# Squares added on VectorE before one sum on TensorE, and a normalisation moved ahead of a low part

### What does this kernel compute?

```python
def rmsnorm(x, g):
    xf = x.astype(jnp.float32)
    y = xf * lax.rsqrt(jnp.mean(xf * xf, axis=-1, keepdims=True) + EPS)
    return (y * g.astype(jnp.float32)).astype(x.dtype)

def mla_attention(cq, ckv, k_pe, cq_g, ckv_g, w_q_up, w_kv_up, q_g, k_g, cos, sin):
    q = (rmsnorm(cq, cq_g) @ w_q_up).reshape(B, L, MLA_HEADS, MLA_QK_DIM)
    kv = (rmsnorm(ckv, ckv_g) @ w_kv_up).reshape(B, L, MLA_HEADS, MLA_NOPE_DIM + MLA_V_DIM)
    k_nope, v = kv[..., :MLA_NOPE_DIM], kv[..., MLA_NOPE_DIM:]
    k = jnp.concatenate([k_nope, jnp.broadcast_to(k_pe[:, :, None, :], ...)], axis=-1)
    q = rmsnorm(q, q_g)
    k = rmsnorm(k, k_g)
    ...
h = h + mix @ w_out[l]
h = h + conv_glu(rmsnorm(h, ffn_norm_g[l]), ...)
```

### What does the change do?

It does three things. The latents' squares are added on VectorE (four blocks to one in a double and a single add; two blocks to one in a single add), a new semaphore `lat_added` tells TensorE, and TensorE sums one block each; the first sum moves from behind chunk 3 to behind chunk 5, ScalarE's inverse norm for it goes behind all high parts of that group, and one more high and low part goes ahead of the latents' own work. `add_squares`, used for the four blocks of every residual and of the first norm, adds in pairs. In step 1 of a head, `mla_normed` goes ahead of `low_part`.

```diff
--- before.py
+++ after.py
@@ -241,6 +241,7 @@
         x_ready = sem("x_ready")
         ss_ready, ss_sum, rs_ready = sem("ss_ready"), sem("ss_sum"), sem("rs_ready")
         lat_hi, lat_ready, lat_sum, lat_rs = sem("lat_hi"), sem("lat_ready"), sem("lat_sum"), sem("lat_rs")
+        lat_added = sem("lat_added")
 
         silu_in, silu_out = sem("silu_in"), sem("silu_out")
         act_hi, act_ready = sem("act_hi"), sem("act_ready")
@@ -584,13 +585,11 @@
                                    scale=vec[:, gain + k:gain + k + 1])
                 return act.activation(quad_b[:, 0:blocks, c0:L], quad_a[:, 0:blocks, c0:L], ACT.Square)
 
-            high_part(AT_CKV, 1)
+            high_parts(AT_CKV, 3, 1)
             act.wait_ge(cq_scaled, 1)
             latent(AT_CQ, 0, CQB, VEC["cq_g"], Q0).then_inc(lat_hi, 1)
-            high_parts(AT_CKV, 4, 2)
+            high_parts(AT_CKV, CD, 3)
             inv_rms(rs_a[:, Q0:L], aux[:, 3, Q0:L], CQB * P, lat_sum, 1, lat_rs)
-            for j in range(4, CD):
-                high_part(AT_CKV, j)
             high_parts(AT_QUP, 2)
             latent(AT_CKV, CQB, CKVB, VEC["ckv_g"], 0)
             act.activation(kpe_g, kpe, ACT.Copy, scale=vec[0:ROPE, VEC["k_rope_g"]:VEC["k_rope_g"] + 1])
@@ -838,11 +837,10 @@
                         .then_inc(bank_free, 1)
 
             def add_squares(n):
-                for ob in range(4):
-                    if ob:
-                        dve.drain()
-                    last = dve.tensor_tensor(ss[:, L - n:L], ss[:, L - n:L], quad_b[:, ob, 0:n], ALU.add)
-                return last
+                for half in (2, 1):
+                    dve.tensor_tensor(quad_b[:, 0:half, 0:n], quad_b[:, 0:half, 0:n], quad_b[:, half:2 * half, 0:n], ALU.add)
+                    dve.drain()
+                return dve.tensor_tensor(ss[:, L - n:L], ss[:, L - n:L], quad_b[:, 0, 0:n], ALU.add)
 
             def residual(at, b0, chunks, gain, cols, dst_cols, xh0, sq0, scale=None, first=0, ahead=False):
 
@@ -1001,14 +999,18 @@
                 last = dve.tensor_tensor(quad_a[:, ob, Q0:L], quad_a[:, ob, Q0:L], rstd[:, Q0:L], ALU.mult)
             last.then_inc(cq_scaled, 1)
             dve.memset(ss[:], 0.0)
-            low_part(AT_CKV, 1)
+            low_parts(AT_CKV, 3, 1)
             dve.wait_ge(lat_hi, 1)
             for k in range(CQB):
                 last = dve.scalar_tensor_tensor(latl[:, k, Q0:L], quad_a[:, k, Q0:L],
                                                 vec[:, VEC["cq_g"] + k:VEC["cq_g"] + k + 1],
                                                 lath[:, k, Q0:L].bitcast(F32), ALU.mult, ALU.subtract)
             last.then_inc(lat_ready, 1)
-            low_parts(AT_CKV, CD, 2)
+            low_part(AT_CKV, 3)
+            dve.tensor_tensor(quad_b[:, 0:2, Q0:L], quad_b[:, 0:2, Q0:L], quad_b[:, 2:4, Q0:L], ALU.add)
+            dve.drain()
+            dve.tensor_tensor(quad_b[:, 0, Q0:L], quad_b[:, 0, Q0:L], quad_b[:, 1, Q0:L], ALU.add).then_inc(lat_added, 1)
+            low_parts(AT_CKV, CD, 4)
             for k in range(CKVB):
                 wait_block(AT_CKV, CD, k)
                 dve.tensor_tensor(quad_a[:, k, :], acc[:, k, 0:L], rstd[:], ALU.mult).then_inc(bank_free, 1)
@@ -1030,6 +1032,8 @@
                 if g == 1:
                     dve.wait_ge(consts_landed, NCONST)
                     rotated(kpe, kpe_g)
+                if g == 2:
+                    dve.tensor_tensor(quad_b[:, 0, :], quad_b[:, 0, :], quad_b[:, 1, :], ALU.add).then_inc(lat_added, 1)
                 if g < 2:
                     times_rms(at, 2, lambda ob: qnope[:, 4 * g + ob, Q0:L], slice(Q0, L), rs_a)
                     continue
@@ -1076,8 +1080,8 @@
                     if na < 0:
                         rotated(sqr[:], qg[:])
                     evict_group()
+                    mla_normed(hd)
                     low_part(AT_QKV, j)
-                    mla_normed(hd)
                 elif step == 2:
                     if na == 0:
                         dve.wait_ge(dist_stored, 16)
@@ -1426,21 +1430,17 @@
             token_sums(sq_used, 4)
             for j in range(CD):
                 chunk(AT_CKV, j, CD, x1(xh), x1(xl), L, blocks=3)
-                if j == 3:
-                    pe.wait_ge(lat_hi, 1)
+                if j == 5:
+                    pe.wait_ge(lat_added, 1)
                     pe.wait_ge(rs_ready, 1)
-                    for k in range(CQB):
-                        last = pe.matmul(aux[:, 3, Q0:L], ones_s[:], quad_b[:, k, Q0:L], start=k == 0, stop=k == CQB - 1)
-                    last.then_inc(lat_sum, 1)
+                    pe.matmul(aux[:, 3, Q0:L], ones_s[:], quad_b[:, 0, Q0:L], start=True, stop=True).then_inc(lat_sum, 1)
             pe.wait_ge(lat_ready, 1)
             group(AT_QUP, 2, xtail(lath), xtail(latl), NQ)
             group(AT_QUP.past(2, 1), 2, xtail(lath), xtail(latl), NQ)
             group(AT_QUP.past(4, 2), 2, xtail(lath), xtail(latl), NQ)
-            pe.wait_ge(lat_hi, 2)
+            pe.wait_ge(lat_added, 2)
             pe.wait_ge(lat_rs, 1)
-            for k in range(CKVB):
-                last = pe.matmul(aux[:, 3, 0:L], ones_s[:], quad_b[:, k, :], start=k == 0, stop=k == CKVB - 1)
-            last.then_inc(lat_sum, 1)
+            pe.matmul(aux[:, 3, 0:L], ones_s[:], quad_b[:, 0, :], start=True, stop=True).then_inc(lat_sum, 1)
             pe.wait_ge(lat_ready, 2)
             for g in range(4):
                 group(AT_KVUP.past(g, g), 1, lambda kt: lath[:, CQB + kt, :], lambda kt: latl[:, CQB + kt, :], L)
```

### What did one profiled run look like?

The page is one execution under the profiler, slowest core; times in us unless marked ns, Lnnn a source line. Parts: engine busy times, 40 slices in busy tenths (PEclk is TensorE's granted clock), DMA queues, the critical chain, the costliest instruction groups (busy, mean ns, idle before and its releaser), DMA issues.

```text
span 2785.5 us, 58122 instructions
## 1 busy us (share of the span) xinstructions
PE 2769.1 (99%) x22890; PEld 2739.7 (98%) x22890; DVE 1651.7 (59%) x2215; ACT 1248.0 (45%) x1553; POOL 83.1 (3%) x123
## 2 busy tenths in 40 slices
PE   9999999999999999999999999999999999999998
PEld 9999999999999999999999999999999999999998
DVE  7667786666666454455555665555655555554444
ACT  6456654434343444433444554444443334444443
POOL 0000000000000000000111400000000000000000
PEclk9999999999999999999999999999999999999999
DMA  7433445555455555555554455555555555555555
GB/s 245 141 131 113 142 160 193 187 178 192 171 196 174 193 178 196 186 186 181 181 178 165 160 172 184 188 183 186 185 186 185 186 183 181 181 182 196 188 180 176
DMA packets 138876, 497.83 MB, mean 179 GB/s; under 512 B 16544, under 2 KB 17056, under 8 KB 138752
## 3 DMA queue, kind: packets, MB, share of 16 engines
q1 hardware_dynamic: 135728, 491.34, 51.5%
q0 software_dynamic: 3024, 4.66, 0.9%
HBM read 493.31 MB, written 2.62 MB: 178 GB/s over the span
## 4 chain that ended last, share of the span: by engine, by line
PE 97%; DVE 1%; ACT 1%; issue 0%; DMA 0%; DVEq 0%; ACTq 0%; SPq 0%
PE acc L1326 31%; PE acc L1328 31%; PE acc L1327 31%; DVE wlo L817 1%; PE aux L1379 1%; PE aux L1460 0%; PE aux L1462 0%; PE aux L1359 0%; ACT whi L461 0%; PE aux L1370 0%; PE aux L1468 0%; PE aux L1454 0%; PE aux L1385 0%; DMA raw<-in_wts 0%; PE aux L1575 0%
## 5 line engine op out<-in xcount | busy, mean ns | idle before, releaser
L817 DVE TENSOR_TENSOR wlo<-raw,whi 128x1024 fp32r<-128x1024 f32 x926 | 1121.5, 1228 | 810.8 <-ACT whi L461 807.3
L1326 PE MATMUL acc<-xh,whi 128*128 128x256 f32 (+3 forms) x4968 | 1411.0, 284 | 1.6 <-DVE wlo L817 1.0
L1328 PE MATMUL acc<-xh,wlo 128*128 128x256 f32 (+3 forms) x4968 | 1399.1, 282 | 0.0
L1327 PE MATMUL acc<-xl,whi 128*128 128x256 f32 (+3 forms) x4968 | 1396.3, 281 | 0.0
L461 ACT ACTIVATE whi<-raw 128x1024 fp32r<-128x1024 f32 x926 | 958.2, 1055 | 889.3 <-PE acc L1328 876.4
L1326 PEld LDWEIGHTS acc<-xh,whi 128*128 128x128 f32 (+1 forms) x4968 | 937.3, 189 | 7.4 <-issue 4.9
L1327 PEld LDWEIGHTS acc<-xl,whi 128*128 128x128 f32 (+1 forms) x4968 | 934.7, 188 | 0.4
L1328 PEld LDWEIGHTS acc<-xh,wlo 128*128 128x128 f32 (+1 forms) x4968 | 934.7, 188 | 0.0
L1326 PE MATMUL acc<-acth,whi 128*128 128x256 f32 x1408 | 395.6, 281 | 0.0
L1328 PE MATMUL acc<-acth,wlo 128*128 128x256 f32 x1408 | 395.6, 281 | 0.0
L1327 PE MATMUL acc<-actl,whi 128*128 128x256 f32 x1408 | 395.6, 281 | 0.0
(11 more groups left out here) (293 smaller groups left out, 2277.6 us busy)
## 6 DMA issues: line engine op xcount, KB each, us to landing
raw<-in_wts SPq DMA_DIRECT2D x928, 512.0 KB, 4.1
bias<-distances POOLq DMA_DIRECT2D x64, 32.0 KB, 3.4
bias<-in_na_bias POOLq DMA_DIRECT2D x8, 217.7 KB, 3.0
h<-in_hT SPq DMA_DIRECT2D x3, 544.0 KB, 4.5
out_T<-result SPq DMA_DIRECT2D x3, 384.0 KB, 2.8
h<-in_hT SPq DMA_DIRECT2D x2, 272.0 KB, 4.1
distances<-quads POOLq DMA_DIRECT2D x1, 512.0 KB, 12.5
out_T<-result SPq DMA_DIRECT2D x1, 512.0 KB, 2.7
```

Source lines behind the costliest of these rows:

```text
L817: dve.tensor_tensor(wlo[:, slot_of(at, j), :], raw[:, slot_of(at, j), :], whi[:, slot_of(at, j), :].bitcast(F32), ALU.subtract).then_inc(l ...
L1326: pe.matmul(dst, hi, x_hi(kt), start=kt == 0, stop=False)
L1327: pe.matmul(dst, hi, x_lo(kt), start=False, stop=False)
L1328: last = pe.matmul(dst, lo, x_hi(kt), start=False, stop=kt == chunks * per_chunk - 1)
```

### How fast was the old version?

| what | value |
|---|---|
| time, median of 3 runs | 2786.84 us (2786.68 to 2787.22) |
| profiled execution, its own time | 2787.14 us |
| its span in the trace | 2785.5 us |
| TensorE (PE) busy | 2769.1 us, 99% |
| VectorE (DVE) busy | 1651.7 us, 59% |
| ScalarE (ACT) busy | 1248.0 us, 45% |
| TensorE granted clock | 0.999 of full speed |
| chain that ended last | PE 97%, DVE 1%, ACT 1% |
| adds into `ss` (L844) | 76, median 426 ns |

### What was expected?

TensorE was taken to bound the kernel everywhere. Removed matmuls 1.3 + 0.5, waits 2.0 + 0.3 and added VectorE work 0 gave 4.1 us off 2786.84, so 2782.7 us, range 2781.2 to 2785.2.

### Did it help?

The changed kernel took 2780.64 us (median of 12 runs, 2779.83 to 2781.7) against 2786.76 us for the kernel before (12 runs, 2786.06 to 2788.02).

What follows compares the result with a forecast made beforehand.

Steps and rivals of the forecast that it cites:

- The removed matmuls: At the two latent sums, six of eight and two of four matmuls go: about 1.3 and 0.5 us off TensorE.
- The three adds that VectorE makes in their place: VectorE's three adds for the latents were put at 0: it idles there and the sums are needed only later.
- The waits before the scores: TensorE's waits shrink as maxima end earlier: 2.0 us in four MLA heads, 0.3 us in an early head awaiting qr.
- The step that failed: Four adds into ss become one double and two single, one drain fewer: put at 0, VectorE being at 59%.
- the opening claim: Whole kernel: TensorE bounds it everywhere, busy 2769.1 of 2785.5 us, with the chain that ended last 97% TensorE.
- The feared case: In eight heads the normalisation waits for norms and delays the low part, some 0.5 us each: 2789 us; slower 0.03.

### Why the forecast had the direction but not the size

The forecast was 2782.7 us, range 2781.2 to 2785.2; measured were 2780.64 us, 6.1 us under the 2786.76 us of the kernel before.

**Main cause.** The gain has three parts, and each was timed with the rest of the kernel as before. The latents' sums gave 1.57 us, the normalisation ahead of the low part 2.66 us, and the adds into `ss` in pairs 1.89 us, together 6.12 us. The forecast had the first two and put the third at 0.

**The removed matmuls: right.** They were priced at 1.3 and 0.5 us by the distance of their starts. In the two traces TensorE is 1.34 and 0.45 us shorter between the same chunks. The three adds that VectorE makes in their place were put at 0, and the changed kernel shows no wait for them. A loss of 0.2 us behind 1534 us, which comes with this part of the change, was not foreseen.

**The waits before the scores: right in sum by luck, partly wrong in place.** 2.0 us were counted for four late MLA heads and 0.3 us for an early one. The traces give 1.56 us for three late heads (0.74, 0.40 and 0.42) and 0.82 us for three early ones (0.22, 0.53 and 0.07), 2.38 us in all. The fourth late head kept its 0.7 us wait: in that head's step 1 VectorE also evicts four blocks of the q projection, the low part behind them waits for nothing, and so there is no idle time for the normalisation to fill. The loss there and the larger gain in the early heads cancelled. The weight-load rows would have priced both: 2.5 us less the 0.9 us of the head that kept its wait, and 0.8 us for the early heads, where the matmul rows had 0.3 us.

**The step that failed: the adds in pairs, put at 0 because VectorE is busy for only 59% of the span.** That share is an average, and the opening claim that TensorE bounds this kernel everywhere fails with it. In the output projection of the neighbourhood half, at 382 to 410 us, a group has four chunks, and VectorE's chain of evictions, residual adds, `xl`, low parts and adds into `ss`, with short gaps in which it waited for no other engine, took 12.36 and 12.09 us a group. In the changed kernel it takes 11.66 and 11.64 us, and TensorE's matmul starts moved by 1.38 us there. With the adds one by one in the otherwise changed kernel it took 2782.5 us, 1.86 us more, and these groups took 12.37 and 12.10 us again. With two more adds (0.67 us) per group in these four groups it took 2.2 us more and each of three periods grew by 0.62 to 0.68 us; with 22 of the same adds in the eleven other residual groups it took the same time within 0.1 us. The row that would have told it was in the trace before: the weight loads waited for VectorE's residual add (L859) six times, 1.1 us.

Another 0.32 us of the pairs came in the first norm, where TensorE's wait for `xl` went from 0.7 to 0.4 us in all four kernels with pairs, and stayed at 0.7 us in the three changed kernels without them.

**What the pairs save.** The four adds and drains took 1.92 us where no gap fell into them, and 2.29 and 2.06 us where one did; the three of the pairs took 1.70 us. So 0.22 us of each call is the change's own, and 0.37 and 0.13 us are a gap that the profile names "issue"; the loop's turn behind it was some 0.1 us longer as well. By the trace a double add of 516 columns takes 0.70 us and a single one of 258 columns 0.43 us, so one double in place of two singles saves 2 x 0.43 - 0.70 = 0.16 us, and the dropped drain about 0.06 us. Of the 1.38 us, then, an estimate from these figures is that 3 x 0.22 = 0.66 us are fewer and longer adds, and the other half is the gap and the longer turn, which a count of operations would not have told.

The Trainium skill, page "VectorE: DVE Perf Modes", section "The TRN2 errata", gives (N + 151) / 0.96 ns for an fp32 add of two tensors; an estimate by that page is 0.695 us for 516 columns and 0.426 us for 258. The trace agrees, with 0.70 and 0.43 us.

**Rival theories.** That those groups gained because work arrived earlier falls: with the normalisation alone they kept 12.38 and 12.10 us, and with the pairs alone they had 11.64 and 11.63 us. The feared case, low parts late behind a normalisation that waits for its norms, did not occur: the matmul rows' waits for low parts are 1.3 us in three waits, before and after.

**Open.** The steps in TensorE's starts that are placed come to 1.34 + 0.45 + 2.38 + 1.38 + 0.32 = 5.87 us of gain. Less the loss of 0.23 us behind 1534 us and with the 0.15 us at 339 us they are 5.79 us, and 0.33 us of the 6.12 us remain, within the 1.9 us over which the changed kernel's twelve runs spread. The gap was there in all four kernels with single adds and in none of the four with pairs; why it goes with the pairs is not shown, nor what makes the loss behind 1534 us.

### What carries over to other kernels?

An engine's share of the whole span does not tell what an operation costs: before an operation is put at zero, look at the stage where it runs, and above all at stages with short groups, where fixed work per group (evictions, residuals, squares) meets few chunks. There, 0.67 us more on VectorE cost TensorE 0.62 to 0.68 us; where groups have 8 or 22 chunks, two more adds a group cost nothing. A bottleneck engine that shows 99% busy can still be paced by another. Here short waits in the weight-load rows told it where the matmul rows showed none, and so did the distance between the starts of like matmuls, 12.35 us a group against 11.67 us.

### What did the runs show of the hardware?

- The matmul rows show no wait at all at 370 to 420 us of the trace before, although TensorE's starts there fell 1.38 us behind those of the changed kernel; the weight-load rows show six waits of up to 0.2 us, 1.1 us in all.
- In the loop over the neighbourhood half's output groups a gap of 0.44 us (0.20 us at each later turn) sits between two of VectorE's adds into `ss` with nothing in the trace to wait for. It stood ahead of the fourth add in the kernel before and in that with the normalisation alone, and ahead of the second one in the two kernels that have the latents' part and single adds. In the four kernels with the pairs it did not show between the adds. So its place shifts with the code around it. The Trainium skill, "Runtime: NRT & Kernel Launch", section "Instruction fetch mechanics", says that instructions are fetched in blocks of 256, and that a taken branch to a block that is not held costs a fetch. No run here shows whether that is the cause.
- In the same loop a gap of 0.18 to 0.20 us with nothing to wait for stands ahead of each of VectorE's twelve residual adds, 2.3 us in all, in every kernel of this document. The same four adds of the group that stands ahead of the loop show no such gap.
- Two adds with no drain between them start 0.34 us apart; with a drain, four of the same size start 0.50 us apart.
